# Preparing sums of weight blocks in pairs and earlier, in a hybrid attention and mixture-of-experts layer

## The chip, the cores and the metric

The kernel runs on one core of a Trainium2 chip. The metric is the device time of one execution in microseconds (us), as the median of several runs. Engines are called PE (TensorE; PEld is its weight load), DVE (VectorE), ACT (ScalarE), POOL (GpSimd) and SP (SyncE); SPq, ACTq and POOLq are the DMA issues of an engine. DMA transfers run on 16 DMA engines that all queues share: queue q1 is SP's, q10 ACT's and q0 POOL's.

## The reference

A decoder layer with 1024 tokens and a width of 1024, all in float32. `n` is the normalized input.

```python
proj = n @ w_in[l]
(q_att, c_kv, q_idx, k_idx, w_idx, r_q, r_k, r_v, r_gate, g_att, g_ret) = jnp.split(proj, points, axis=-1)
# top-256 indexed attention (8 heads) and chunkwise retention (4 heads)
y_att = att.reshape(B, S, ATT_Q_W) @ w_att_branch[l]
y_ret = (jax.nn.silu(r_gate) * ret.reshape(B, S, RET_V_W)) @ w_ret_branch[l]
mixed = jax.nn.sigmoid(g_att) * y_att + jax.nn.sigmoid(g_ret) * y_ret
h = h + mixed @ w_out[l]
# then a mixture of 16 SwiGLU experts, top 2 of one group, on rms_norm(h)
```

## The kernel before

**Products.** A float32 matrix is split into a high part (ACT's cast `hi`, line 1504) and a low remainder (POOL's subtraction `lo`, line 2632), and a product is three matmuls (lines 977 to 979). Weights stream in chunks of 128x512: SP loads a chunk into one of four `w_raw` slots once POOL's `lo` of the chunk four before has read it, ACT makes `w_hi`, POOL makes `w_lo`, PE uses both.

**Sums of blocks.** Eight matrices of 1024x1024 (groups 0 to 7: four column blocks of `w_in` for the projections, 4 and 5 the two gates, 6 and 7 `w_att` and `w_ret`) are multiplied by a seven-product scheme: the matrix is cut in four 512x512 quarters, and four of the seven products need a sum of quarters. The sums are built in DRAM (`sums_dram`), before the chunks that read them are loaded. For one group these are four copies of 1 MB (`copy_quarter` on SP for groups 0 to 3, `copy_sums` on POOL for 4 to 7), and then four accumulating transfers on POOL in three stages (`add_sums`: stage 0 adds a quarter to `m5` and one to `m7`, stage 1 adds `m5` to `m6`, stage 2 adds `m6` to `m3`). Each stage, and `copy_sums`, begins with a wait of POOL on the semaphore `sums_added`, for all of POOL's earlier sum transfers. What stands behind that wait in POOL's order waits with it.

**Order of the stages.** Input norm; key and index projections; index scores (DVE, line 2111); then the stage of the 28 projection products (`proj`, 112 chunks) in which DVE also counts for the top-256 choice (`pick`, line 2148) and converts the turned activations (`turned_n_lo`, line 2038), each in a fixed order; then retention heads, interleaved with four half products of the gates (`first_half`, chunks `ga` to `ga + 15`); the attention tiles t = 0 to 7 (8 heads each); the rest of the gate products (`m6`, `m7`, `m4`, `m5`, `m3`, 8 chunks each); the branch products; `w_out`; routing; 31 expert tiles.

**Around the change.** POOL: the sums of groups 0 and 1 are added during the index scores; those of group 2 inside the projection loop at chunks 2, 8 and 14; `means(i)` and `scales(i)` per retention head, with the `lo` calls of `first_half`; `scale_rows(t)` scales the query rows of tile t, which PE turns (`turn_q`) for the attention. Between these stand the sums of groups 4 to 6, one group at a time; group 7's stand in the loops of `m6` to `m5`. SP: in retention round i the loads of the next head (`load_head`, `load_rk`), four chunks, the gate rows `load_gate(i + 1)` and the stores `store_first(i)`. In the attention, chunks `m6` to `m6 + 3` are loaded at t == 5 after `sums_added` has reached 512 (groups 4 and 5 ready). ACT: `hi`, statistics, `out_turn(h)` and its stores to `ret_dram`, silu of the gate rows, in a fixed order. `qT_lo` of even tiles t >= 2 has its first half at `up_at`, the place of `first_out[0]`, so DVE waits for those stores at tile 2.

Of the kernel before, what the change touches and what calls it, by code (L numbers as in the profile page):

```python
# [40 lines left out]
KT = D // P  # L41
HA, DH = 8, 128
# [7 lines left out]
BANK = 512  # L50
# [148 lines left out]
def program(nc, w, scratch, out):  # L199
    ctx = ExitStack()  # L200
    with ctx:
# [37 lines left out]
        NR, NH = 4, 4  # L239
# [15 lines left out]
        def r1t(name, shape, off, dt=F32):  # L255
# [41 lines left out]
        qT_hi = [r1t(f"qT_hi{i}", [P, HA, P], 2048 + i * D, F32R) for i in range(2)]  # L297

        qT_lo = [[sb(f"qT_lo{2 * i + g}", [P, 4, P], F32R, at=at) for g, at in enumerate(pair)] for i, pair in enumerate(
            [(up_at, wr_at + 4 * BANK * (NR + NH - 1)),  # L300
             (wr_at + 4 * BANK * (NR + 2 * NH - 1), r1 + 4 * 18432)])]
        qT_lo_first = [r1t(f"qT_lo_first{g}", [P, 4, P], 4096 + 3 * g * S + BANK, F32R) for g in range(2)]
        prob = [r1t(f"prob{i}", [P, S], 4096 + i * S) for i in range(4)]
# [134 lines left out]

        SUMS = {"m7": 0, "m5": 1, "m6": 2, "m3": 3}
        w_sums = scratch["sums"]  # L440
        SUMS_GATES, SUMS_BRANCH = 512, (640, 768)

        def sum_rows(g, name):
            at = (4 * g + SUMS[name]) * BANK
# [283 lines left out]
        def _(sp):  # L728
# [118 lines left out]
            for t in range(NT):  # L847
                if t + 3 < NT:
                    load_q(t + 3)
                if t == 1:  # L850
                    for u in (64, 65):
                        load_turned_n(u)
                if t == 5:
                    sp.wait_ge(sums_added, SUMS_GATES)
                    for c in range(m6, m6 + NR):
                        load_chunk(c)
                if t == 4:
                    for u in (66, 67):
                        load_turned_n(u)
                if t == NT - 1:  # L860
                    bk.wait_read(sp, ("lg", HA * (NT - 1) - 1))
                    for c in range(m6 + NR, m6 + NR + NH - 1):
                        load_chunk(c)
                for g in range(2):
                    bk.wait_read(sp, ("pv", t, g))
                sp.dma_start(att_dram.rearrange("(h p) s -> p h s", p=P)[:, :, t * P:(t + 1) * P],
                             aT[t % 2][:]).then_inc(att_stored[t % 2], 16)
# [16 lines left out]
                    row = (4 * q0 + c % 4) * P  # L884
                    sp.dma_start(a_raw[at][:], src[row:row + P, q1 * BANK:(q1 + 1) * BANK]).then_inc(raw_in[at], 16)
            for c in range(m6 + KT, number["wo0"] * KT):
                if c == branch_at + NQ // 2:
                    sp.wait_ge(sums_added, SUMS_BRANCH[1])
                load_chunk(c)
                if c == m6 + KT + 3:  # L890
                    sp.wait_ge(first_in, 32)
                    for i in range(2):
                        sp.dma_start(sig[2 * i][:, :, 0:BANK], kept_rows[2 * i + 1]).then_inc(first_in, 16)
                if c == gb + 24:
                    sp.wait_ge(gate_in, 16 * HR + 32)
                    sp.wait_ge(t_lo, 64 + 8)
                    load_sum(0, 0)
                if c == branch_at - 8:
                    for i in range(2):
                        sp.wait_ge(ret_stored[i], 32 * HR)  # L900
                    sp.wait_ge(sums_added, SUMS_BRANCH[0])
                if 0 <= c - branch_at + 4 < NQ:
                    load_turned(c - branch_at + 4)
            for c in range(number["wo0"] * KT, len(chunks)):
# [587 lines left out]
        def _(act):  # L1492
# [266 lines left out]
            for m in range(STEPS + LAG + 4):  # L1759
                if m < STEPS:  # L1760
                    t, h = divmod(m, HA)
                    if m == 7 * HA:
                        for c in range(m6, m6 + NH - 1):
                            hi(c)
                    if m in LATE_AT:
                        turned_n_hi(NPC + LATE_AT.index(m))
                    nk = (t + 1) * P
                    bk.wait_read(act, ("lg", m))
                    A(prob[h % 4][:, :nk], prob[h % 4][:, :nk], ACT.Exp, bias=small[:, 128 + h:129 + h],
                      scale=-1.0, accum_out=small[:, 144 + h:145 + h]).then_inc(ex_done, 1)  # L1770
# [234 lines left out]
        def _(dve):  # L2005
# [238 lines left out]
            keep_first(0)  # L2244
            def out_qT(t, g):

                if (t, g) == (2, 0):
                    dve.wait_ge(first_stored[0], 16 * 8)
                if (t, g) == (1, 1):
                    for i in range(2):  # L2250
                        dve.wait_ge(ret_stored[i], 32 * HR)
                dve.wait_ge(kq_hi_done, 2 + 2 * t + g + 1)
                name = ("qT", t, g)
                bk.read(V.tensor_tensor((qT_lo[t % 2] if t else qT_lo_first)[g][:].rearrange("p h q -> p (h q)"), bank(name),
                                        qT_hi[t % 2][:, 4 * g:4 * g + 4, :].rearrange("p h q -> p (h q)").bitcast(F32), ALU.subtract), name)
# [355 lines left out]
        def _(pool):  # L2611
# [14 lines left out]
            def lo(c):  # L2626

                if c >= len(chunks):
                    return
                width = width_of(c)  # L2630
                pool.wait_ge(hi_ready, c + 1)
                G.tensor_tensor(w_lo[c % NH][:, :width], split_from(c)[:, :width], w_hi[c % NH][:, :width].bitcast(F32),  # L2632
                                ALU.subtract).then_inc(lo_ready, 1)
# [15 lines left out]
            rstd(small[:, 40:48], small[:, 24:32], NT, DI, (kv_rstd, 1))  # L2649
            def add_sums(stage, groups):  # L2650

                done = 64 * groups[0] if groups[0] < 4 else 128 * groups[0] - 192
                if stage == 0:
                    if groups[0] < 4:
                        pool.wait_ge(sums_in, 64 * (groups[0] + 1))
# [25 lines left out]
            rstd(small[:, 56:64], small[:, 48:56], NT, DH, (k_rstd, 1))  # L2681
            add_sums(1, (1,))
            add_sums(2, (1,))

            pool.wait_ge(rest_in, 16)

# [22 lines left out]
                rstd(small[:, 120:128], small[:, 112:120], NT, DV, (o_rstd, 1))  # L2709
                pool.wait_ge(o_rstd, h + 1)  # L2710

            adds_at = {2: (0, (2,)), 8: (1, (2,)), 14: (2, (2,)), 36: (0, (3,)), 44: (1, (3,)), 52: (2, (3,))}
            for c in range(NPC):
                lo(proj_at + c + NH - 1)
                if c in adds_at:
# [3 lines left out]
            for i in range(4):  # L2719
                c = ga + 4 * i + NH - 1  # L2720
                means(i)
                lo(c)
                scales(i)
                for x in range(1, 4 if i < 3 else 1):
                    lo(c + x)
                if i == 2:
                    scale_rows(0)
            scale_rows(1)
            copy_sums((4,))
            for t in range(2, NT):  # L2730
                scale_rows(t)
                if t < 5:
                    add_sums(t - 2, (4,))
                elif t == 5:
                    copy_sums((5,))
                elif t == 6:
                    add_sums(0, (5,))
                    add_sums(1, (5,))
            add_sums(2, (5,))
            copy_sums((6,))  # L2740
            for stage in range(3):
                add_sums(stage, (6,))
            for c in range(m6, m6 + NH - 1):
                lo(c)
            pool.wait_ge(p_done, STEPS)
            def rstd2(g):
                gs = slice(4 * g, 4 * g + 4)
# [2 lines left out]
                seq(G.tensor_tensor(small[:, 288:296][:, gs], small[:, 280:288][:, gs], small[:, 296:304][:, gs], ALU.add))  # L2750
                rstd(small[:, 288:296][:, gs], small[:, 288:296][:, gs], 4, D, (h_rstd, 1))
            for b in blocks[m6 // KT:number["wo1b"]]:
                for k in range(KT):
                    lo(number[b[0]] * KT + k + NH - 1)
                    if k == 4 and b[0] in REST[:4]:
                        stage = REST.index(b[0])
                        if stage == 0:
                            copy_sums((7,))
                        else:
                            add_sums(stage - 1, (7,))  # L2760
            for k in range(KT):
                lo(number["wo1b"] * KT + k + NH - 1)
                if k == 3:
# [101 lines left out]
```

## Time and profile before

| what | us |
|---|---|
| median of 3 runs | 1506.74 (1501.48 to 1508.51) |
| the profiled execution | 1501.48, its span 1499.4 |
| PE busy | 1392.6 (93% of the span) |
| DVE busy | 1121.6 (75%) |
| ACT busy | 870.6 (58%) |
| POOL busy | 670.5 (45%) |
| mean granted TensorE clock | 0.959 |

All times in the rows are us from the start of the span. A clock of 1.00 is 2.4 GHz, 0.50 is 1.2 GHz. The stages: index scores to 163, projections to 489, retention with the first gate products to 600, attention to 774, gate and branch products to about 1020, the rest after that.

### The profile page before, as it was taken

To read this page: it belongs to the slowest core of one execution; us is meant where nothing else is said; L and a number is where in the kernel's file an instruction comes from. 1 tells how busy PE (TensorE), PEld (TensorE's weight loads), DVE (VectorE), ACT (ScalarE), POOL (GpSimd) and SP (SyncE) were. 2 spreads that over 40 slices of the span, in tenths; PEclk is the share of its full clock that TensorE was granted. 3 is DMA by queue.
4 is the path that set the end of the run, shared out by engine and by line. 5 is a ranking of instruction groups with operands and counts; after the bars stand their busy time and mean duration, and the time that the engine had idled before them with its cause. 6 is when DMAs were issued, how large, how long until landed. Compare 5 with 4: busy or idle time off the path is not lost.

```text
span 1499.4 us, 19630 instructions
## 1 busy us (share of the span) xinstructions
PE 1392.6 (93%) x6518; PEld 1138.9 (76%) x6518; DVE 1121.6 (75%) x1581; ACT 870.6 (58%) x1528; POOL 670.5 (45%) x474
## 2 busy tenths in 40 slices
PE   6999989999999897799997999999998599999995
PEld 6887878888877786567765888887886488888884
DVE  6828999999999844666623557888744699998994
ACT  5238634345852776666732546363345388888884
POOL 4621354545452634221113545555332457665654
PEclk9997999999999998799998999999999599999998
DMA  5997798895854575979839876674346898989895
GB/s 192 365 241 148 181 300 278 207 315 170 295 156 159 192 274 185 253 204 234 181 107 326 206 213 215 197 247 133 111 153 220 304 295 207 309 233 353 269 281 77
DMA packets 153363, 336.74 MB, mean 225 GB/s; under 512 B 14896, under 2 KB 32688, under 8 KB 149040
## 3 DMA queue, kind: packets, MB, share of 16 engines
q1 hardware_dynamic: 111904, 227.49, 44.5%
q0 software_dynamic: 28496, 82.85, 25.8%
q10 hardware_dynamic: 12864, 25.17, 4.5%
q8 instruction: 52, 0.85, 0.2%
q14 instruction: 47, 0.39, 0.1%
HBM read 323.92 MB, written 125.83 MB: 300 GB/s over the span
## 4 chain that ended last, share of the span: by engine, by line
PE 59%; DVE 22%; DMA 6%; ACT 5%; issue 4%; POOL 2%; SPq 1%; ACTq 0%; DVEq 0%; POOLq 0%
PE ps L977 16%; PE ps L979 16%; PE ps L978 16%; DVE hits L2148 7%; PE ps L1298 4%; DVE dist L2111 2%; DVE n_lo L2038 2%; PE ps L1288 2%; PE ps L1432 2%; DMA e_raw<-in_w_up 1%; DMA w_raw<-in_w_in 1%; DVE e_lo L2570 1%; DVE top_change L2165 1%; DVE half_p L2041 1%; DMA f_sum<-turned_dram 1%
## 5 line engine op out<-in xcount | busy, mean ns | idle before, releaser
L2632 POOL TENSOR_TENSOR w_lo<-w_raw,w_hi 128x512 fp32r<-128x512 f32 (+1 forms) x264 | 383.4, 1474 | 445.3 <-ACT w_hi L1504 444.7
L1504 ACT CAST w_hi<-w_raw 128x512 fp32r<-128x512 f32 (+1 forms) x264 | 161.3, 616 | 308.8 <-PE ps L979 246.1
L977 PE MATMUL ps<-n_hi,w_hi 128*128 128x512 f32 x624 | 247.9, 397 | 19.2 <-POOL w_lo L2632 16.7
L978 PE MATMUL ps<-n_lo,w_hi 128*128 128x512 f32 x624 | 246.0, 394 | 0.0
L979 PE MATMUL ps<-n_hi,w_lo 128*128 128x512 f32 x624 | 245.6, 394 | 0.0
L2570 DVE TENSOR_TENSOR e_lo<-e_raw,e_hi 128x2048 fp32r<-128x2048 f32 x93 | 213.1, 2295 | 23.6 <-ACT e_hi L1944 23.0
L977 PE MATMUL ps<-w_hi,n_hi 128*128 128x512 f32 (+1 forms) x528 | 202.9, 384 | 10.2 <-DVE n_lo L2038 5.5
L979 PE MATMUL ps<-w_hi,n_lo 128*128 128x512 f32 (+1 forms) x528 | 201.1, 381 | 0.0
L978 PE MATMUL ps<-w_lo,n_hi 128*128 128x512 f32 (+1 forms) x528 | 200.9, 380 | 0.0
L1944 ACT CAST e_hi<-e_raw 128x2048 fp32r<-128x2048 f32 x93 | 177.7, 1914 | 33.9 <-DMA e_raw<-in_w_up 17.5
L2794 POOL DMA_INDIRECT out<-e_y,dest x62 | 138.7, 2237 | 101.3 <-DMA out<-e_y,dest 75.3
L2148 DVE TENSOR_SCALAR_CACHE_REDUCE hits<-dist,top_bound 128x384 uint8<-128x384 f32 (+2 forms) x192 | 171.7, 941 | 0.5
L977 PEld LDWEIGHTS ps<-n_hi,w_hi 128*128 128x128 f32 x624 | 119.0, 191 | 47.9 <-POOL w_lo L2632 19.0
L979 PEld LDWEIGHTS ps<-n_hi,w_lo 128*128 128x128 f32 x624 | 119.0, 191 | 25.2
L978 PEld LDWEIGHTS ps<-n_lo,w_hi 128*128 128x128 f32 x624 | 118.9, 191 | 24.8 <-issue 0.2
L977 PEld LDWEIGHTS ps<-w_hi,n_hi 128*128 128x128 f32 x528 | 99.7, 189 | 30.9 <-issue 8.3
L979 PEld LDWEIGHTS ps<-w_hi,n_lo 128*128 128x128 f32 x528 | 99.6, 189 | 18.3
L978 PEld LDWEIGHTS ps<-w_lo,n_hi 128*128 128x128 f32 x528 | 99.7, 189 | 17.7
L977 PE MATMUL ps<-e_hi,x_hi 128*128 128x512 f32 x248 | 101.0, 407 | 2.9 <-DVE x_lo L2574 2.4
L979 PE MATMUL ps<-e_hi,x_lo 128*128 128x512 f32 x248 | 97.9, 395 | 0.0
L978 PE MATMUL ps<-e_lo,x_hi 128*128 128x512 f32 x248 | 97.6, 394 | 0.0
L2274 DVE CUSTOM_DVE_ANT_0 prob<-ps,dist 128x128 f32<-128x128 f32 (+7 forms) x64 | 48.4, 756 | 34.8 <-PE ps L979 32.4
(287 smaller groups left out, 2669.0 us busy)
## 6 DMA issues: line engine op xcount, KB each, us to landing
w_raw<-sums_dram SPq DMA_DIRECT2D x128, 256.0 KB, 3.9
e_raw<-in_w_gate SPq DMA_DIRECT2D x64, 512.0 KB
e_raw<-in_w_up SPq DMA_DIRECT2D x64, 512.0 KB
e_raw<-in_w_down SPq DMA_DIRECT2D x32, 1024.0 KB
w_raw<-in_w_in SPq DMA_DIRECT2D x80, 256.0 KB, 5.4
sums_dram<-in_w_in POOLq DMA_DIRECT2D x20, 1024.0 KB, 11.0
sums_dram<-in_w_in SPq DMA_DIRECT2D x16, 1024.0 KB, 10.5
sums_dram<-sums_dram POOLq DMA_DIRECT2D x16, 1024.0 KB, 8.3
```

The source lines that it names most:

```text
L977: mm(out, a[0], b[0], start=first, stop=False, skip_group_check=skip)
L978: mm(out, a[0], b[1], start=False, stop=False, skip_group_check=skip)
L979: return mm(out, a[1], b[0], start=False, stop=last, skip_group_check=skip)
L1288: last = tr(bank(name)[:, kt % 4 * P:(kt % 4 + 1) * P], prob[h % 4][:, kt * P:(kt + 1) * P], ident)
L1298: last = mm(bank(name), kvu[:, kt, DH:2 * DH], pT[:, kt, g], start=kt == 0, stop=kt == t)
L1504: nc.scalar.copy(w_hi[c % NH][:, :width], split_from(c)[:, :width]).then_inc(hi_ready, 1)
L1944: nc.scalar.copy(split_at(e_hi, i, j)[:], e_raw[i.buffer][j][:]).then_inc(ehi_done[j], 1)
L2148: seq.mark(V.tensor_scalar(hits[i % 2][:, :(t + 1) * P], scores(t), bounds(i), None, op, ALU.add, accum_out=sums[:, i:i + 1]))
L2274: bk.read(V.tensor_tensor_reduce(out=prob[h % 4][:, :nk], in0=ps[:, c:c + nk], in1=dist[:, tile_off(t):tile_off(t) + nk], scale=-(2.0 ** - ...
L2570: V.tensor_tensor(split_at(e_lo, i, j)[:], e_raw[i.buffer][j][:], split_at(e_hi, i, j)[:].bitcast(F32), ALU.subtract).then_inc(elo_done[j], 1)
L2632: G.tensor_tensor(w_lo[c % NH][:, :width], split_from(c)[:, :width], w_hi[c % NH][:, :width].bitcast(F32), ALU.subtract).then_inc(lo_ready, 1)
L2794: G.indirect_dma_start(out=out_halves, out_offset=bass.IndirectOffsetOnAxis(ap=dest[j][:, n:n + 1], axis=0), in_=e_y[i.buffer][:, j * BANK ...
```

## The change

It moves the sums of groups 2 and 4 to 7 earlier, and treats 4 with 5 and 6 with 7 as pairs (eight copies at once, and twice the transfers in each stage); it frees `up_at` of `qT_lo` and uses `w_raw[3]` for it; and it loads and casts the first three `m6` chunks at tiles 3 and 5 in place of four at 5 and three at 7.

```diff
-            [(up_at, wr_at + 4 * BANK * (NR + NH - 1)),
+            [(wr_at + 4 * BANK * (NR - 1), wr_at + 4 * BANK * (NR + NH - 1)),
-        SUMS_GATES, SUMS_BRANCH = 512, (640, 768)
+        SUMS_GATES, SUMS_BRANCH = 512, 768
...
-                if t == 5:
+                if t == 3:
                     sp.wait_ge(sums_added, SUMS_GATES)
-                    for c in range(m6, m6 + NR):
+                    for c in range(m6, m6 + NR - 1):
                         load_chunk(c)
...
-                    for c in range(m6 + NR, m6 + NR + NH - 1):
+                    for c in range(m6 + NR - 1, m6 + NR + NH - 1):
                         load_chunk(c)
...
-                if c == branch_at + NQ // 2:
-                    sp.wait_ge(sums_added, SUMS_BRANCH[1])
...
-                    sp.wait_ge(sums_added, SUMS_BRANCH[0])
+                    sp.wait_ge(sums_added, SUMS_BRANCH)
...
-                    if m == 7 * HA:
+                    if m == 5 * HA:
                         for c in range(m6, m6 + NH - 1):
                             hi(c)
...
-                if (t, g) == (2, 0):
-                    dve.wait_ge(first_stored[0], 16 * 8)
...
-                done = 64 * groups[0] if groups[0] < 4 else 128 * groups[0] - 192
+                done = 64 * groups[0] if groups[0] < 4 else 128 * groups[0] - 128
...
             add_sums(1, (1,))
             add_sums(2, (1,))
+            for stage in range(3):
+                add_sums(stage, (2,))
...
-            adds_at = {2: (0, (2,)), 8: (1, (2,)), 14: (2, (2,)), 36: (0, (3,)), 44: (1, (3,)), 52: (2, (3,))}
+            adds_at = {36: (0, (3,)), 44: (1, (3,)), 52: (2, (3,))}
...
+                if i == 0:
+                    copy_sums((4, 5))
                 if i == 2:
                     scale_rows(0)
+                if i >= 2:
+                    add_sums(i - 2, (4, 5))
             scale_rows(1)
-            copy_sums((4,))
             for t in range(2, NT):
                 scale_rows(t)
-                if t < 5:
-                    add_sums(t - 2, (4,))
-                elif t == 5:
-                    copy_sums((5,))
-                elif t == 6:
-                    add_sums(0, (5,))
-                    add_sums(1, (5,))
-            add_sums(2, (5,))
-            copy_sums((6,))
-            for stage in range(3):
-                add_sums(stage, (6,))
+                if t == 2:
+                    add_sums(2, (4, 5))
+                if t == 4:
+                    copy_sums((6, 7))
+                if t >= 6:
+                    add_sums(t - 6, (6, 7))
             for c in range(m6, m6 + NH - 1):
                 lo(c)
+            add_sums(2, (6, 7))
...
             for b in blocks[m6 // KT:number["wo1b"]]:
-                for k in range(KT):
-                    lo(number[b[0]] * KT + k + NH - 1)
-                    if k == 4 and b[0] in REST[:4]:
-                        stage = REST.index(b[0])
-                        if stage == 0:
-                            copy_sums((7,))
-                        else:
-                            add_sums(stage - 1, (7,))
+                ahead(b[0])
```

## Rows read from the trace of the kernel before

**Rows 1.** The page, chain that ended last, by engine.
```profile
PE 59%; DVE 22%; DMA 6%; ACT 5%; issue 4%; POOL 2%; SPq 1%; ACTq 0%; DVEq 0%; POOLq 0%
```

**Rows 2.** Timeline of PE after the attention: start, duration, line; idle before it, releaser.
```profile
798.12 0.80 PE L977 MATMUL ps<-n_hi,w_hi 128*128 128x512 f32 x1 [4.66 <-POOL w_lo L2632]
809.56 0.79 PE L977 MATMUL ps<-n_hi,w_hi 128*128 128x512 f32 x1 [6.00 <-POOL w_lo L2632]
```

**Rows 3.** Timeline of POOL at the same place.
```profile
806.34 1.88 POOL L2673 DMA_DIRECT2D sums_dram<-in_w_ret  x3 [7.66 <-issue]
```

**Rows 4.** Windows there: PE, PEld, DVE, ACT, POOL busy; granted clock; DMA share, GB/s.
```profile
800.00:802.00 2.00, 2.00 (x6) 1.61 (x5) 1.50 (x3) 0.00 (x0) 0.00 (x0) 0.50 1.02 250
...
814.00:816.00 2.00, 2.00 (x10) 1.64 (x10) 0.00 (x0) 0.00 (x0) 0.00 (x0) 1.00 1.06 309
```

**Rows 5.** Timeline of POOL, index scores and start of the projections.
```profile
119.57 1.01 POOL L2658 DMA_DIRECT2D sums_dram<-in_w_in  x1 [7.37 <-DMA sums_dram<-sums_dram]
...
134.40 0.88 POOL L2663 DMA_DIRECT2D sums_dram<-sums_dram  x1 [9.53 <-DMA sums_dram<-in_w_in]
142.35 0.82 POOL L2667 DMA_DIRECT2D sums_dram<-sums_dram  x1 [7.07 <-DMA sums_dram<-sums_dram]
162.57 4.72 POOL L2632 TENSOR_TENSOR w_lo<-w_raw,w_hi 128x512 fp32r<-128x512 f32 x3 [19.41 <-ACT w_hi L1504]
```

**Rows 6.** Timeline of PE, first matmul of the fourth projection chunk.
```profile
166.29 0.39 PE L977 MATMUL ps<-n_hi,w_hi 128*128 128x512 f32 x1
```

**Rows 7.** Timeline of DVE, conversion of the ninth chunk's activations.
```profile
178.13 0.68 DVE L2038 TENSOR_TENSOR n_lo<-t_raw,n_hi 128x512 fp32r<-128x512 f32 x1
```

**Rows 8.** Windows of the projections, columns as in rows 4.
```profile
160.00:180.00 20.00, 20.00 (x90) 16.58 (x89) 19.62 (x35) 10.98 (x19) 11.29 (x9) 1.00 0.88 223
140.00:500.00 360.00, 344.17 (x1529) 282.81 (x1528) 349.58 (x646) 188.42 (x415) 167.45 (x123) 0.98 0.75 229
```

**Rows 9.** Timeline of POOL in the retention stage.
```profile
516.04 2.79 POOL L2632 TENSOR_TENSOR w_lo<-w_raw,w_hi 128x512 fp32r<-128x512 f32 x2 [1.38 <-ACT w_hi L1504]
...
569.61 1.89 POOL L2697 TENSOR_TENSOR qrow<-qrow,small 128x1024 f32<-128x1024 f32 x1
...
586.28 1.90 POOL L2697 TENSOR_TENSOR qrow<-qrow,small 128x1024 f32<-128x1024 f32 x1
588.12 2.78 POOL L2673 DMA_DIRECT2D sums_dram<-in_w_in  x4
```

**Rows 10.** Timeline of SP's issues in the retention stage.
```profile
521.38 0.38 SPq L788 DMA_DIRECT2D gate<-proj_dram  x1
```

**Rows 11.** Timeline of ACT in the retention stage and at attention tile 0.
```profile
539.17 0.62 ACT L1504 CAST w_hi<-w_raw 128x512 fp32r<-128x512 f32 x1 [3.62 <-DMA w_raw<-in_w_in]
...
603.95 0.57 ACT L1717 CAST qT_hi<-ps 128x512 fp32r<-128x512 f32 x1
```

**Rows 12.** Timeline of PE in the retention stage.
```profile
546.13 2.21 PE L1227 MATMUL ps<-rqT,rkT 128*128 128x128 f32 x16 [0.40 <-ACT ro L1689]
```

**Rows 13.** DMA queues from 519 to 542: packets, MB, share of 16 engines.
```profile
q1 hardware_dynamic: 3517, 5.24, 68.8%
```

**Rows 14.** DMA queues from 588 to 612.
```profile
q0 software_dynamic: 1088, 4.19, 54.7%
```

**Rows 15.** DMA queues from 812 to 816, copies beside chunk loads.
```profile
q0 software_dynamic: 255, 0.98, 85.1%
q1 hardware_dynamic: 124, 0.24, 19.2%
```

**Rows 16.** DMA queues from 656 to 660, copies beside a store and a load.
```profile
q1 hardware_dynamic: 1102, 0.82, 61.6%
q0 software_dynamic: 147, 0.54, 44.4%
```

**Rows 17.** Timeline of DVE, the same eight instructions for heads 2 and 3.
```profile
559.60 2.67 DVE L2134 TENSOR_SCALAR ro<-ro,small 128x256 f32<-128x256 f32 x8 [3.66 <-POOL small L2620]
...
586.24 4.41 DVE L2134 TENSOR_SCALAR ro<-ro,small 128x256 f32<-128x256 f32 x8 [16.56 <-POOL small L2620]
```

## The prediction

> **What bounds the kernel now.** I read the page's chain first: PE and DVE carry 81% of it between them, DMA 6%, POOL 2% [rows 1]. A change that only moves POOL's transfers can matter in two ways: POOL stands in a wait while PE needs a `w_lo` or scaled rows, or its transfers slow a load that stands in the chain. So I looked in the timelines for the places where the sums stand today and where they go, and asked at each what PE and ACT wait for, and then in the DMA queues window by window for how POOL's queue and SP's share the engines.
>
> The reader is to see four places. After the attention PE idles twice, 4.66 and 6.00 us, both times for a `w_lo` [rows 2]; before the second, POOL stood 7.66 us inside the issue of group 7's copies [rows 3]. After an idle time of this size the clock is at its lower level for some us, and is back at 814 [rows 4]. In the index scores POOL has 19.41 us free between its last stage of group 1 and its next `lo` [rows 5]. In the projections PE is busy 344 and DVE 350 of 360 us [rows 8]: neither has room. In the retention stage the load of chunk `ga + 8` ends an idle time of ACT [rows 11], and what follows in ACT's order (silu, casts, `out_phase2`) is what PE waits for at 546 [rows 12]: no slack behind that load.
>
> **Part 1, group 2 earlier.** Its three stages now stand ahead of the `lo` calls of the projections. Stage 2 of group 1 is issued at 142.35 and lands 7.95 us later, as the stage before it did (134.40 to 142.35), at 150.3. Then stage 0: from its first issue to the next stage 14.83 us (119.57 to 134.40), so stage 1 is issued at 165.1, stage 2 at 173.1, and POOL is free at 173.9 [rows 5]. The `lo` of the fourth chunk starts at 162.57 now; it becomes 11.3 us late. It is ready at 173.9 + 4.72/3 = 175.5. PE begins that chunk at 166.29 [rows 6], so PE stalls 9.2 us. A chunk of 12 matmuls takes 20 / 90 x 12 = 2.7 us [rows 8]; with some 5 us at the lower clock behind the stall, where work takes twice as long, another 2.7: PE is 12 late. DVE's conversion at 178.13 [rows 7] needs the fifth chunk used, today at 166.29 + 2 x 2.7 = 171.7, then at 183.7, plus ACT's cast: about 184.5, so DVE stands 6 us. The rest of PE's delay goes into its own idle 16 us of the stage, but DVE is busy 97% and has little to give back. I take **+6**; bounds 0 (DVE's counting is elastic and closes the gap) and +12 (nothing is made good).
>
> **Part 2, eight copies at retention round 0.** They are issued when POOL's `lo` calls end, 516.04 + 2.79 = 518.8 [rows 9], at 0.7 us each [588.12, 2.78 for four, rows 9], so POOL itself is back before it is needed. But 2.6 us later SP issues the gate rows (521.38) [rows 10], then `store_first(0)`, head 3's loads and chunk `ga + 8`, 4.25 MB in one queue, and the last lands at 539.17 [rows 11]. Four copies take 54.7% of 24 us = 13.1 us of all engines [rows 14], eight 26.3. SP's queue takes 68.8% of 23 us = 15.8 us [rows 13], of which about 2 are later chunks: 13.8 up to `ga + 8`. Beside large copies the chunk loads get a fifth of the engines, 19.2% against 85.1% [rows 15]. At that share the copies end after 26.3 / 0.85 = 31 us, at about 551, SP's queue has had 6 of its 13.8 us, and `ga + 8` lands at 551 + 7.8 = 559: **+20**. Bounds: where a store and a load of small rows ran beside copies, SP's queue got 61.6% [rows 16]; 13.8 / 0.616 = 22.4, or +9 only. With all copies ahead of it: 26.3 less the head start of 2.6, +24. I take +20, as rows 15 have chunk loads and both queues full. Behind a PE idle time of this length comes the lower clock, +2.5 as above.
>
> The Trainium skill (DMA: Bandwidth & Descriptors, Queues, rings and completion order) says that each DMA engine takes turns between the queues, a packet at a time. The counts of rows 15, 255 against 124, don't show even turns. By even turns all 2,176 copy packets would still go ahead of the some 3,000 of SP's queue, and the term would be near its upper bound.
>
> **Part 3, the adds of groups 4 and 5.** Stage 0 (four transfers) is issued at 571.5, after `scale_rows(0)` [rows 9]; a pair takes 14.8 us [rows 5], four about 28, so POOL stands at stage 1 until about 600 instead of running `scale_rows(1)` at 586.28 [rows 9]. That row block ends at about 602; ACT casts the turned rows at 603.95 [rows 11]: just in time. And `scale_rows(1)` no longer runs beside DVE's eight `ro` instructions, which took 4.41 us beside it and 2.67 without [rows 17]: -1.7 in front of PE's turn. The copies of group 4 leave the stores of the last head alone, but the adds take their place. I take **0** for all of part 3, between -3 and +6 (the adds land late, `turn_q` of tile 1 waits).
>
> The Trainium skill (SBUF — State Buffer, Who interferes with whom) says that DVE and POOL share a port pair which one instruction holds alone; rows 17 agree. By it alone part 3 would be -1.7.
>
> **Part 4, the copies of groups 6 and 7, their adds.** Issued in tile 4 and after 6 and 7, done by about 745. The attention keeps as many copies as now (eight), so I take 0. The `lo` calls of `m6` come at about 725, 50 us before PE needs them.
>
> **Part 5, group 7 leaves the `m6` to `m5` loops.** The 6.00 us of PE [rows 2] go, and with them the lower clock behind it: 809.56 to about 813.2 is 3.6 us at half speed [rows 4], so 1.8. **-7.8**. The first idle time (4.66) stays, it hangs on 4 MB of SP's own loads. What is next: PE is busy throughout from 810 on and nothing there gets faster.
>
> **At no cost:** `qT_lo` in `w_raw[3]`, the dropped DVE wait (stores of 595, needed about 630), three chunks loaded and cast two tiles earlier (0.6 us of ACT each), one wait of SP for two. Without that cover, each would cost its own us or less.
>
> **Sum:** 6 + 20 + 2.5 + 0 - 7.8 = +20.7. The profiled execution took 1501.48, so 1522.2. It is the fastest of the three; the median is 5.3 higher. With half to all of that, 1525 to 1527; I say 1525.
>
> **Rivals.**
> - *Even sharing, small loss.* SP's queue gets 60% as in rows 16, and DVE closes part 1's gap: 9 + 1 - 7.8 + 0 = +2, 1504 to 1509. For it: gate and `rv` rows are short, as the loads in rows 16. Against: rows 15.
> - *Faster: the copies cost nothing.* The loads ahead of `ga + 8` go first or the copies start late, and only the gains count: -7.8 - 1.7 = -9.5, 1492 to 1497. It decides if `ga + 8` is less than 3 us late and part 1 costs nothing. Against: the head start of 2.6 us, and rows 12.
> - *POOL blocked longer.* The issue wait of rows 3 comes with eight copies or four adds outstanding and stands in front of `means(1)` or `means(3)`: some 10 us more, +31, 1533 to 1538.
> - *No gain after the attention.* The 6 us turn into a wait for a late load there: +28, 1530 to 1535.
>
> **Chances:** the forecast 0.50, even sharing 0.17, faster 0.10, POOL blocked 0.18, no gain 0.05. The range 1504 to 1545 leaves out the faster case and the tails. This kernel's runs tell 0.5% (7.5 us) from no change: slower 0.73, same 0.17, faster 0.10.
>
> **What would show it.** PE idle about 9 us at 166, for `w_lo`. Eight copies at about 525 (all is 6 later), ACT idle some 20 us for the chunk load, PE idle as long before the retention head 3. In the windows there, q0 above 70% and q1 below 30%. No PE idle at `m7`, one of 4 to 5 us left before it. The prediction is wrong if the chunk load lands within 10 us of its time, or if POOL stands in `copy_sums` long enough to be the releaser itself.

## The result and the profile after

The changed kernel took 1546.24 us (median of 4 runs, 1545.61 to 1551.66) beside 1507.40 for the kernel before: ratio 1.0274, 95% interval 1.0239 to 1.0309. Timed again beside later experiments it was 1.0245 (1.0220 to 1.0271). So it is 37 to 41 us slower, where 18 were forecast; the forecast range ended at 1545. Its profiled execution took 1538.81 us (span 1536.7); like before's it is faster than the median.

The page's chain, the row that answers to [rows 1]: DMA's share went from 6 to 13%, POOL's from 2 to 4%.

```profile
PE 62%; DMA 13%; DVE 10%; issue 5%; POOL 4%; ACT 4%; SPq 1%; ACTq 0%; DVEq 0%; POOLq 0%
```

**Where the time went.** Four milestones mark the same work in every version: POOL's last step on S_QR ahead of the retention (S_QR are the columns with the factors that `scale_rows` uses), the first instruction of `scales(3)`, the attention's last store, and the end. The first three in the kernel after, from the timelines of POOL (twice) and SP:

```profile
512.81 0.33 POOL L2691 TENSOR_TENSOR small<-small,cst 128x64 f32<-128x64 f32 x1
...
625.89 0.20 POOL L2615 TENSOR_SCALAR small<-small 128x8 f32<-128x8 f32 x1 [3.93 <-ACT junk L1694]
...
822.42 0.37 SPq L866 DMA_DIRECT2D att_dram<-aT  x1
```

Before, they are at 505.54, 584.29 and 775.11. The stretches between them, for all the versions of this study (one profiled execution each; us):

| version | to S_QR | retention | attention | rest |
|---|---|---|---|---|
| before | 505.5 | 78.8 | 190.8 | 724.3 |
| after | 512.8 | 113.1 | 196.5 | 714.3 |
| after again (e13) | 516.1 | 113.5 | 198.5 | 714.0 |
| e1 part 1 alone | 511.7 | 77.1 | 191.8 | 724.8 |
| e2 eight copies early | 510.2 | 101.9 | 188.8 | 725.7 |
| e3 four copies early | 513.1 | 89.7 | 188.0 | 730.2 |
| e4 after, one more copy | 520.1 | 102.2 | 201.9 | 720.6 |
| e5, e12 group 7's copies | 509.8, 510.4 | 78.5, 78.7 | 191.2, 190.6 | 718.3, 713.4 |
| e6 after, adds and copies late | 513.2 | 100.8 | 189.4 | 713.9 |
| e7 after without part 1 | 514.2 | 113.8 | 200.1 | 714.2 |
| e8 copies by ACT | 513.8 | 96.1 | 188.2 | 725.0 |
| e9 after, adds alone late | 510.3 | 101.3 | 231.2 | 713.7 |
| e10 after, copies alone late | 510.7 | 112.9 | 187.3 | 713.7 |
| e11 groups 6, 7 paired | 512.6 | 79.0 | 189.5 | 723.0 |
| e14 after, one small transfer | 513.2 | 101.7 | 205.5 | 716.0 |
| e15 after, copies split | 514.5 | 112.3 | 188.9 | 716.1 |

The first column needs care: e2, e3, e5, e8, e11 and e12 have nothing changed ahead of S_QR, and reach it at 509.8 to 513.8, against 505.5 in the profiled run of before. So after's +7.3 there is mostly scatter. The middle columns repeat within a few us.

**Part 1.** Timeline of POOL after, the rows that answer to [rows 5], then PE and DVE:

```profile
167.89 0.81 POOL L2659 DMA_DIRECT2D sums_dram<-sums_dram  x1 [13.30 <-DMA sums_dram<-in_w_in]
176.67 0.80 POOL L2663 DMA_DIRECT2D sums_dram<-sums_dram  x1 [7.97 <-DMA sums_dram<-sums_dram]
177.22 5.22 POOL L2628 TENSOR_TENSOR w_lo<-w_raw,w_hi 128x512 fp32r<-128x512 f32 x4
```
```profile
178.82 0.79 PE L975 MATMUL ps<-n_hi,w_hi 128*128 128x512 f32 x1 [11.80 <-POOL w_lo L2628]
```
```profile
186.41 0.69 DVE L2036 TENSOR_TENSOR n_lo<-t_raw,n_hi 128x512 fp32r<-128x512 f32 x1 [12.66 <-ACT n_hi L1607]
```

Both stalls are there and longer than forecast (9.2 and 6); how little is left of them in the end, e1 shows.

**Part 2.** The timelines of POOL and ACT in the retention stage: eight copies at 526.0, then the load of chunk `ga + 8` holds ACT for 26.73 us where it was 3.62 [rows 11].

```profile
526.02 5.09 POOL L2669 DMA_DIRECT2D sums_dram<-in_w_in  x8
```
```profile
569.52 0.62 ACT L1502 CAST w_hi<-w_raw 128x512 fp32r<-128x512 f32 x1 [26.73 <-DMA w_raw<-in_w_in]
```

PE waits behind ACT for 22.38 us, as forecast ahead of the retention of head 3:

```profile
574.37 2.17 PE L1218 MATMUL ps<-cst,rkT 128*128 128x128 f32 x8 [22.38 <-ACT ro L1687]
```

Part of the load's delay is spent before it is issued. SP stands in one issue for 17.80 us, so the four chunk loads behind it go out at 559.71 in place of 527.91. Timeline of SP before, then after, the same instruction:

```profile
525.65 2.23 SPq L780 DMA_DIRECT2D rkT<-proj_dram  x1
```
```profile
541.87 17.80 SPq L780 DMA_DIRECT2D rkT<-proj_dram  x1
```

The DMA queues from 540 to 544, and from 548 to 552 (packets, MB, share):

```profile
q0 software_dynamic: 272, 1.04, 83.2%
q1 hardware_dynamic: 273, 0.28, 20.9%
q10 hardware_dynamic: 24, 0.05, 3.1%
```
```profile
q0 software_dynamic: 209, 0.82, 55.0%
q10 hardware_dynamic: 209, 0.38, 26.0%
q1 hardware_dynamic: 214, 0.33, 22.5%
```

In the first window the copies' queue and SP's moved equal numbers of packets, in the second all three queues did. The bytes are not equal: in the first, SP's packets are about 1 KB, the copies' 4 KB. SP's queue gets a fifth of the engines, as forecast, but with even turns and small packets.

**Parts 3 and 4.** POOL's timeline from round 3 on. Ahead of `means(3)` it stands 13.88 us inside the issue of the second add, and ahead of the sixth row block, `scale_rows(5)`, 27.18 us inside the issue of the eighth copy. A wait of this kind, `<-issue`, is called an issue wait below: nothing else that the profile shows holds the engine.

```profile
600.55 1.89 POOL L2695 TENSOR_TENSOR qrow<-qrow,small 128x1024 f32<-128x1024 f32 x1
602.38 1.11 POOL L2654 DMA_DIRECT2D sums_dram<-in_w_in  x1
617.38 1.04 POOL L2655 DMA_DIRECT2D sums_dram<-in_w_in  x1 [13.88 <-issue]
...
636.74 1.73 POOL L2659 DMA_DIRECT2D sums_dram<-sums_dram  x2 [8.90 <-DMA sums_dram<-in_w_in]
637.92 2.48 POOL L2695 TENSOR_TENSOR qrow<-qrow,small 128x1024 f32<-128x1024 f32 x1
...
674.37 2.54 POOL L2669 DMA_DIRECT2D sums_dram<-in_w_att  x4
676.87 1.88 POOL L2669 DMA_DIRECT2D sums_dram<-in_w_ret  x3
705.93 0.64 POOL L2669 DMA_DIRECT2D sums_dram<-in_w_ret  x1 [27.18 <-issue]
706.57 3.76 POOL L2695 TENSOR_TENSOR qrow<-qrow,small 128x1024 f32<-128x1024 f32 x2
```

And PE, who waits for both: first for the `w_lo` behind the adds, later for the row block behind the copies.

```profile
622.02 0.79 PE L975 MATMUL ps<-n_hi,w_hi 128*128 128x512 f32 x1 [4.54 <-POOL w_lo L2628]
632.92 3.67 PE L1259 MATMUL ps<-cst,ro 128*128 128x128 f32 x16 [5.85 <-DVE ro L2135]
...
708.54 1.11 PE L983 MATMUL ps<-cst,qrow 128*128 128x128 f32 x4 [6.88 <-POOL qrow L2695]
```

The row block had a second reason to be late. SP issued its load behind the copies, at 679.42, and it landed 24.7 us later, at about 704.1 (4.7 us in e10, where the copies come later). So POOL could have scaled the block some 2 us earlier than it did, not 27.

```profile
679.42 0.74 SPq L795 DMA_DIRECT2D qrow<-proj_dram  x1
```

**Part 5.** Of the two idle times of [rows 2], one is left, and "rest" is 10.0 us shorter than before:

```profile
845.14 0.79 PE L975 MATMUL ps<-n_hi,w_hi 128*128 128x512 f32 x1 [4.36 <-POOL w_lo L2628]
```

In the two profiled runs: +7.3 (mostly scatter) +34.3 +5.7 −10.0 = +37.3.

### The profile page after: what moved, and what is told of

Same layout as the page of the kernel before. It is cut to its first block, busy times and chain, and to the rows that moved or that the text cites. A ratio compares the mean times of both kernels' runs of the same rounds, so it can differ in the third digit from the quotient of the medians.

```text
span 1536.7 us, 19629 instructions
## 1 busy us (share of the span) xinstructions
PE 1392.8 (91%) x6518; PEld 1140.7 (74%) x6518; DVE 1101.8 (72%) x1581; ACT 871.6 (57%) x1528; POOL 674.0 (44%) x474
## 4 chain that ended last, share of the span: by engine, by line
PE 62%; DMA 13%; DVE 10%; issue 5%; POOL 4%; ACT 4%; SPq 1%; ACTq 0%; DVEq 0%; POOLq 0%
PE ps L975 17%; PE ps L977 17%; PE ps L976 17%; DMA sums_dram<-in_w_in 3%; PE ps L1296 3%; DMA sums_dram<-sums_dram 3%; DVE hits L2146 2%; PE ps L1430 2%; PE ps L1286 1%; POOL w_lo L2628 1%; DMA t_raw<-turned_dram 1%; DMA e_raw<-in_w_up 1%; DMA w_raw<-in_w_in 1%; DVE n_lo L2036 1%; DMA ret_dram<-rT_out 1%
## 5 line engine op out<-in xcount | busy, mean ns | idle before, releaser
L2566 DVE TENSOR_TENSOR e_lo<-e_raw,e_hi 128x2048 fp32r<-128x2048 f32 x93 | 213.0, 2293 | 23.2 <-ACT e_hi L1942 23.1
```

The lines of the kernel that those rows point to most:

```text
L2566: V.tensor_tensor(split_at(e_lo, i, j)[:], e_raw[i.buffer][j][:], split_at(e_hi, i, j)[:].bitcast(F32), ALU.subtract).then_inc(elo_done[j], 1)
```

## The experiments

**e1: part 1 alone.** On the kernel before:

```diff
             add_sums(2, (1,))
+            for stage in range(3):
+                add_sums(stage, (2,))
-            adds_at = {2: (0, (2,)), 8: (1, (2,)), 14: (2, (2,)), 36: (0, (3,)), 44: (1, (3,)), 52: (2, (3,))}
+            adds_at = {36: (0, (3,)), 44: (1, (3,)), 52: (2, (3,))}
```

> The kernel before, with part 1 alone: group 2's three stages ahead of the projections. Theory (the sum of the milestones in the two traces): the delay of 7.3 us that the copies' issue and the first S_QR scale showed after the change comes from here, through a PE stall at the fourth projection chunk and a wait of DVE behind it; the kernel is 6 to 8 us slower (ratio 1.004 to 1.005), with PE idle at about 170 for a w_lo of POOL. Rival (elastic): DVE's counting work closes the gap by the end of the projections; within 1 us of before. If it is above 10 us, nothing is made good.

1.0018 (0.9996 to 1.0041), 12 runs against 23: +2.7 us, between nothing and 6. PE idles 10.40 and DVE 11.29 us, and nearly all of it is made good by S_QR. The rival is nearer than the theory.

**e2 and e3: part 2 alone, whole and half.** On the kernel before; e3 moves group 4 only.

```diff
+                if i == 0:
+                    copy_sums((4, 5))
                 if i == 2:
                     scale_rows(0)
             scale_rows(1)
-            copy_sums((4,))
...
-                elif t == 5:
-                    copy_sums((5,))
```

> The kernel before, with the copies of groups 4 and 5 (eight, 8 MB) in retention round 0 and nothing else of the change; the adds of group 4 stay where they are, behind scale_rows(2). Theory: the chunk load of round 3 lands some 23 us late behind the copies, ACT idles about 25 us for it, the kernel is 18 to 23 us slower (ratio 1.012 to 1.015); the long issue wait of POOL falls behind scale_rows(1) and costs nothing. Rival (the loss is made by the blocked POOL, not by the load): the load is late but the kernel is under 10 us slower.

> Half the dose of the run before: only group 4's four copies (4 MB) in retention round 0. By a delay in proportion to the bytes ahead of SP's queue: 9 to 12 us slower (ratio 1.006 to 1.008), ACT idle about 15 us at the chunk load. Rival (a threshold: the four copies end, after some 15 us, before the queue's last and largest loads start): under 3 us slower. Rival (any copies in the queue cost the same, by order and not by bytes): near the 20 us of the full dose.

e2: 1.0152 (1.0119 to 1.0185), +22.9 us. e3: 1.0072 (1.0050 to 1.0095), +10.9. The retention stretch grew by 23.1 and 10.9 us: 2.7 to 2.9 us for each MB ahead of the loads, about in proportion. ACT idled 25.71 and 14.93 us for the chunk load. The rivals are out: the blocked POOL of e2 (under 10 us), the threshold and the order of e3. In e2 the queues from 536 to 548:

```profile
q0 software_dynamic: 773, 2.97, 65.9%
q1 hardware_dynamic: 772, 0.87, 21.0%
q10 hardware_dynamic: 405, 0.76, 16.4%
```

**e4 and e14: one more transfer in POOL's queue.** On the kernel after; 1 MB in e4, 32 KB in e14 (with `[0:16]` on both sides). A wait for `pad_in` stands ahead of the copies in tile 4.

```diff
             for stage in range(3):
                 add_sums(stage, (2,))
+            G.dma_start(sum_rows(7, "m7"), quarter(7, 0, 0)).then_inc(pad_in, 16)
```

> The kernel after, with one more transfer of POOL (a copy of 1 MB, into rows that a later copy writes again) right behind group 2's adds; everything else as after. It moves every later transfer of POOL's queue by one place. Theory: POOL's issue wait of 13.88 us inside the second add of groups 4 and 5 comes from the place in the queue (a limited number of outstanding or a wrap of it) and not from the engines' load; moved by one copy, the wait falls on another issue, before or behind that add, and is of another length; if it falls on the copies of round 0 or on an issue with nothing outstanding, means(3) comes 10 us earlier and the kernel gains 8 to 11 us against after (ratio against before 1.020 to 1.022). Rival (the wait stands for the engines being full, whatever the place): the wait stays at the second add, 13 to 15 us, and the time stays within 2 us of after's 1546 (1.026 to 1.028).

> The kernel after with one more transfer of POOL behind group 2's adds, as in the run with one more copy, but of 16 rows (32 KB) instead of 512 (1 MB). If the place of the issue wait goes by the number of transfers, both waits of after (13.88 and 27.18 us) are gone as with the large one, and the time is 4 to 10 us under after's. If it goes by what each transfer takes up in the queue (its rows or packets), the waits stay inside the second add of groups 4 and 5 and the eighth copy of groups 6 and 7, and the time is within 3 us of after's.

e4: 1.0203 (1.0170 to 1.0235). e14: 1.0185 (1.0156 to 1.0213), beside 1.0245 for after measured with it. In both, both issue waits are gone. POOL in e14:

```profile
601.87 1.90 POOL L2697 TENSOR_TENSOR qrow<-qrow,small 128x1024 f32<-128x1024 f32 x1
603.71 1.12 POOL L2655 DMA_DIRECT2D sums_dram<-in_w_in  x1
604.46 1.46 POOL L2656 DMA_DIRECT2D sums_dram<-in_w_in  x1
...
640.37 1.71 POOL L2660 DMA_DIRECT2D sums_dram<-sums_dram  x2 [23.54 <-DMA sums_dram<-in_w_in]
641.54 4.31 POOL L2697 TENSOR_TENSOR qrow<-qrow,small 128x1024 f32<-128x1024 f32 x2
...
703.62 1.89 POOL L2697 TENSOR_TENSOR qrow<-qrow,small 128x1024 f32<-128x1024 f32 x1 [26.21 <-DMA qrow<-proj_dram]
```

So these issue waits belong to a place in POOL's order of transfers, not to full engines alone, and 32 KB remove them as well as 1 MB: bytes don't set them. Retention is 11 us shorter, as expected. But 5 to 9 us come back in the attention: `scale_rows(1)` still stands behind the wait for stage 1, which ends 38.5 us after `scale_rows(0)` in e14 and 36.2 in after. PE, which is there earlier now, waits 13.53 us for that row block, where after shows no wait for it. Later it still waits for the row block behind the copies:

```profile
644.07 1.12 PE L984 MATMUL ps<-cst,qrow 128*128 128x128 f32 x4 [13.53 <-POOL qrow L2697]
...
705.57 1.11 PE L984 MATMUL ps<-cst,qrow 128*128 128x128 f32 x4 [4.64 <-POOL qrow L2697]
```

In both places two blockers stood in line, and taking one away mostly uncovered the other. In the retention they are the issue wait and the wait for stage 1. At the sixth row block they are the issue wait and the block's own load: without the issue wait of 27.18 us POOL idles 26.21 us for that load, and PE still waits 4.64 us (3.77 in e4), against 6.88 in after and 4.91 in e13. The issue wait there is worth about 2 us at most.

**e6, e9 and e10: POOL's list written otherwise.** On the kernel after. e6 moves the adds of groups 4 and 5 and the copies of 6 and 7; e9 only the adds, e10 only the copies.

```diff
-                if i >= 2:
-                    add_sums(i - 2, (4, 5))
...
-                if t == 2:
-                    add_sums(2, (4, 5))
-                if t == 4:
-                    copy_sums((6, 7))
-                if t >= 6:
-                    add_sums(t - 6, (6, 7))
+                if t < 5:
+                    add_sums(t - 2, (4, 5))
+                if t == 6:
+                    copy_sums((6, 7))
+            for stage in range(2):
+                add_sums(stage, (6, 7))
```

> The kernel after, with POOL's list in the retention and the attention written otherwise: the adds of groups 4 and 5 stand behind scale_rows(2), (3) and (4), the copies of groups 6 and 7 behind scale_rows(6), their adds behind the last scale_rows; parts 1, 2 and 5 as after. Theory (the place of POOL's transfers ahead of means(3) and scale_rows is what the prediction took at 0 and what costs): scales(3) comes 10 to 11 us earlier, scale_rows(1) is not held by the wait for stage 1, the attention loses its extra 6 us, and the kernel is 14 to 18 us faster than after: 1528 to 1532, ratio 1.014 to 1.017. Rival (the engines are full with the copies and adds, and the order of POOL's list only moves the same wait): within 4 us of after, ratio 1.025 to 1.028.

> The kernel after, with only the adds of groups 4 and 5 moved behind scale_rows(2), (3) and (4); the copies of groups 6 and 7 stay in tile 4. The run with both moved was 24 us faster than after. Theory (most of that is part 3: the issue wait of 13.88 us ahead of means(3) and the wait for stage 1 ahead of scale_rows(1)): 16 to 22 us faster than after, ratio 1.013 to 1.017, and the rest belongs to the copies in tile 4. Rival (part 4, the 27.18 us inside the copies, is the larger share): 5 to 12 us faster, ratio 1.019 to 1.024.

> The kernel after, with only the copies of groups 6 and 7 moved behind scale_rows(6), and their adds behind the last scale_rows; the adds of groups 4 and 5 stay in the retention as after. Theory (part 4 costs the 6.88 us that TensorE waited for a scaled row block behind the copies): 3 to 7 us faster than after, ratio 1.0225 to 1.0255. Rival (part 4 is the larger share of the 24 us): 10 us faster or more, ratio under 1.021. If neither this run nor the one before it comes near its share, the two waits cover one another.

e6: 1.0116 (1.0086 to 1.0147), 24 us under after's first measurement, 19 under its second, and near the parts 1, 2 and 5 alone (2.7 + 22.9 − 10.0 = 15.6; measured 17.5). e10: 1.0158 (1.0123 to 1.0193), 13 to 17 under after: the rival's number, part 4 is the larger share. Moving the copies takes away both blockers of the sixth row block, its late load and the issue wait, so e10 does not tell them apart. e9: 1.0356 (1.0317 to 1.0395), 12 to 17 *over* after, which neither theory had. Its timeline says why: stage 2 was issued at 678.07, so the copies first waited for it to land, then went through the 24 us of the eighth copy, all ahead of `scale_rows(5)`:

```profile
678.07 1.72 POOL L2663 DMA_DIRECT2D sums_dram<-sums_dram  x2 [10.43 <-DMA sums_dram<-sums_dram]
692.30 2.53 POOL L2669 DMA_DIRECT2D sums_dram<-in_w_att  x4 [12.51 <-DMA sums_dram<-sums_dram]
694.80 1.87 POOL L2669 DMA_DIRECT2D sums_dram<-in_w_ret  x3
720.61 0.64 POOL L2669 DMA_DIRECT2D sums_dram<-in_w_ret  x1 [23.94 <-issue]
```
```profile
723.22 1.11 PE L983 MATMUL ps<-cst,qrow 128*128 128x128 f32 x4 [35.24 <-POOL qrow L2695]
```

With the copies at the same place of the list as in after, PE's wait for this block goes from 6.88 to 35.24 us, only because what stands ahead of them is over later. Here it is POOL's order alone: the block's load was issued at 665.73, ahead of the copies, and landed 15.6 us later, 40 us before POOL came to it. e9 shows that transfers in POOL's list can hold a row block, and that the price is not a fixed term: it is how late the block behind them gets.

**e15: the copies split.** On the kernel after, group 6 copied in tile 4, group 7 behind `scale_rows(6)`.

```diff
                 if t == 4:
-                    copy_sums((6, 7))
+                    copy_sums((6,))
+                if t == 6:
+                    copy_sums((7,), 512)
```

> The kernel after with the copies of group 6 in tile 4 as there, those of group 7 behind scale_rows(6), their adds behind the last scale_rows. The order of POOL's transfers is that of after. Theory (what costs in part 4 is POOL standing inside the eighth copy until the outstanding ones have landed, ahead of scale_rows(5)): the wait moves behind scale_rows(6) with three or four copies outstanding, about 10 to 14 us long, TensorE waits for no row block, and the time is that of the version with all eight moved, ratio 1.0145 to 1.0175. Rival (four copies beside the attention's loads are enough to hold a row block): halfway or nearer to after, 1.020 or more.

The profile is as the theory has it: the issue wait is 12.43 us, behind `scale_rows(6)`, no wait of PE for a row block, attention 188.9. The time, 1.0227 (1.0197 to 1.0258), is the rival's: 3 us under after as measured with it, though its retention and attention are within 2 us of e10's. The profile and the time don't agree, and the run settles nothing. It has four copies ahead of the row block's load, which landed after 16.3 us.

**e7: the change without part 1.** `adds_at` as before, no adds of group 2 ahead of the projections.

> The kernel after, with part 1 undone: group 2's stages at the projection chunks 2, 8 and 14 as before. Theory (part 1 by itself measured 2.8 us, between -0.6 and 6.2): 0 to 6 us faster than after, 1540 to 1545, ratio 1.0225 to 1.0265; no idle time of PE at 178. Rival (part 1 costs the 7.3 us by which the copies of round 0 were later in the profiled run of after): 7 us faster or more, under 1539, ratio under 1.0215.

1.0223 (1.0195 to 1.0252), 3 to 8 us under after: between the two expectations, with e1 on the theory's side.

**e8: the eight copies by ScalarE.** As e2, but the transfers are issued from ScalarE's queue:

```diff
+                if i == 0:
+                    act.wait_ge(sums_added, 256)
+                    for g in (4, 5):
+                        for name, r, q in (("m7", 0, 0), ("m5", 1, 0), ("m6", 0, 0), ("m3", 0, 1)):
+                            act.dma_start(sum_rows(g, name), quarter(g, r, q)).then_inc(sums_in, 16)
```

> The kernel before with the eight copies of groups 4 and 5 in retention round 0, as in the run with only these copies, but issued by ScalarE into its own DMA queue, behind the casts of that round. Theory (the engines serve the queues by packets, and the bytes of the copies go through ahead of the loads whoever issues them): the load of round 3 is late by 20 us or more, ratio 1.013 to 1.017. Rival (GpSimd's software queue is what crowds SP's queue out; two hardware queues share evenly): half of it, 8 to 12 us slower, ratio 1.005 to 1.009.

1.0128 (1.0100 to 1.0156), 19 us. The number is just under the theory's and far from the rival's, the reason is not the theory's: ScalarE stood in the issue of its last four copies, and the chunk load held it only 0.50 us afterwards.

```profile
524.49 18.00 ACTq L1758 DMA_DIRECT2D sums_dram<-in_w_in  x4
542.54 0.47 ACT L1689 ACTIVATE ro<-ps,cst 128x256 f32<-128x256 f32 x1 [17.78 <-issue]
```

The queues from 536 to 548 take turns here too, 1,320 packets to 1,322, so the even turns are not special to GpSimd's queue:

```profile
q10 hardware_dynamic: 1320, 2.61, 63.6%
q1 hardware_dynamic: 1322, 1.71, 40.7%
```

**e5, e12, e11: the gain of part 5 by itself.** On the kernel before. e5 and e12 are one kernel:

```diff
             for c in range(m6, m6 + NH - 1):
                 lo(c)
+            copy_sums((7,))
             pool.wait_ge(p_done, STEPS)
...
-                        if stage == 0:
-                            copy_sums((7,))
-                        else:
+                        if stage:
                             add_sums(stage - 1, (7,))
```

e11 instead copies and adds groups 6 and 7 together behind the last `scale_rows`, and leaves only `lo` calls in the `m6` to `m5` loops.

> The kernel before, with one thing of the change in another form: group 7's four copies are issued at the end of POOL's attention list, ahead of its wait for p_done, instead of between the lo calls of m7; its adds stay in the m7, m4 and m5 loops. Theory (part 5 of the prediction, by itself): POOL no longer stands in the copies' issue while PE wants a w_lo; PE's idle time of 6.00 us goes, with the lower clock behind it: 7 to 10 us faster, about 1498 (ratio 0.9935 to 0.9955), faster than both kernels. Rival (the late w_lo follows its chunk's load, not the issue wait): PE stands as long at the same chunk for the load, within 2 us of before. Second rival: the copies now run beside SP's own 4 MB behind the attention and make the first idle time longer; within 2 us of before or slower.

> The same kernel as in the run that moved group 7's four copies alone (0.9953), beside the version above on the same chip: 0.993 to 0.998 if that gain holds.

> The kernel before, with the last part of the change alone: the copies of groups 6 and 7 go together behind the attention's last scale_rows, their stage 0 ahead of the m6 calls and stages 1 and 2 behind them, and the m6 to m5 loops are lo calls alone; nothing is earlier in the index scores, the retention or the loads. Theory (the stretch behind the attention took 724.3 us before, 718.3 with group 7's copies alone moved, 714.3 in after): 8 to 11 us faster than before, about 1498 to 1499 at before's median of 1507.5 (ratio 0.9925 to 0.995), 1 to 4 us faster than the version with the copies alone moved. Rival (the issue wait of some 26 us inside eight copies in a row, and the adds behind it, hold the lo calls of m6): TensorE waits for w_lo at m6, within 3 us of before or slower.

e5: 0.9953 (0.9930 to 0.9976). e12: 0.9955 (0.9932 to 0.9977). Both measurements have it 7 us faster than before, and it beats both kernels: 1498.85 and 1497.37 us. PE's 6.00 us at the second chunk are gone in e12; in e5 idle times of 2.19 and 4.21 are left. e11: 0.9998 (0.9976 to 1.0020), no gain. Its last adds were issued at 784.81, beside SP's loads behind the attention, and PE idled once, for long:

```profile
811.88 0.79 PE L977 MATMUL ps<-n_hi,w_hi 128*128 128x512 f32 x1 [12.48 <-POOL w_lo L2632]
```

The rival had the place, a `w_lo` of `m6`, but not the cause: POOL was past its adds and waited 18.67 us for ACT's `w_hi`, and ACT waited for a load of SP that the adds ran beside, 20.11 us where before it was 12.29.

```profile
809.35 0.62 ACT L1830 CAST n_hi<-f_sum 128x512 fp32r<-128x512 f32 x1 [20.11 <-DMA f_sum<-turned_dram]
```

In this form part 5 gained nothing where its last adds ran beside these loads; in after, where it did gain, they are over before them (last adds at 757.49, last store of the attention at 822.42).

**e13: the kernel after again.**

> The kernel after, unchanged, timed in more runs beside the variants below: 1.024 to 1.031 if its first measurement holds. It fixes the shares: with 1.0158 for the copies of tile 4 moved alone and 1.0116 with the adds moved too, part 4 would be worth 12 to 20 us and part 3 about 6.

1.0245 (1.0220 to 1.0271), 1541.66 us.

## Why the prediction was wrong

**The step that failed is "I take 0" for part 3 and again for part 4.** The runs put 19 to 24 us there (after against e6). The rest of the sum, 6 + 20 + 2.5 − 7.8 = 20.7, has its counterpart in e6, which measured 17.5. What stood in the two places is work of POOL for others behind a wait of POOL, and a load of SP behind the copies; the prediction had priced neither.

- *Part 1, +6:* measured 2.7 (−0.6 to 6.2). The stalls were under-estimated (11.80 and 12.66 us), their recovery more so; the lower bound, "DVE's counting is elastic and closes the gap", was nearer.
- *Part 2, +20 and +2.5 for the clock:* 22.9 alone. The size was right. After PE's idle time of 22.38 us the granted clock was 0.50 from 574 to 578, 0.84 to 580 and then 1.00, by an estimate 2 us lost. The reason was half right: rows 15 were read as uneven turns, but in after and e2, with eight copies ahead of SP's loads, the packets came out even (272 to 273, 773 to 772). Why rows 15 and 16 differ, no view shows; a queue that was at times empty would do it. The Trainium skill (DMA: Bandwidth & Descriptors, Queues, rings and completion order) says that an engine takes turns between queues by the packet; these counts agree. By that rule the prediction had put the term near its upper bound, +24, and e2's 22.9 is near it. Not forecast was that SP would stand 17.80 us in an issue.
- *Part 3, 0:* 6.4 us by the times (e10 against e6, whose intervals overlap), 10 by the stretches. Two terms failed. The four adds were costed at 28 us until stage 1; they took 34.4 (602.38 to 636.74), and 36.7 in e14, where no issue wait was among them, so "just in time" was late. And the issue wait, 13.88 us, stood ahead of `means(3)`. It was in the rivals and not in the sum; without it the retention is 11 us shorter (e4, e14). The small gain did come: the eight `ro` instructions took 2.67 us beside no `scale_rows`, against 4.41 [rows 17].
- *Part 4, 0:* 13 to 17 us by the times (after and e13 against e10), 9 to 11 by the stretches. The reason given was "the attention keeps as many copies as now". That counts traffic. What mattered is that eight in one place stand ahead of one row block, in two ways: its load lands 24.7 us after its issue, behind the copies, and POOL cannot issue the eighth copy for 27.18 us. The first alone still costs PE a wait of 3.77 and 4.64 us (e4, e14); both together cost 4.91 and 6.88 (e13, after). With the lower clock behind it (0.50 and 0.56 from 708 to 712, some 1.6 us by an estimate) the wait of after comes to 8.5 us. That covers its longer attention stretch, 9.2 us, but not the 13 to 17 of the times; where the rest lies is not shown.
- *Part 5, −7.8:* −10.0 in the stretch behind the attention, −7 with group 7's copies alone moved (e5, e12). Right in place and near in size, though not by itself: with the pairs behind the attention's last `scale_rows` the gain is gone (e11).
- *At no cost:* no wait of after's trace was found for it.

Of the rivals, *POOL blocked longer* (+31) had the issue wait and one of its two places, and was given 0.18. One of the prediction's own signs of being wrong came true: POOL stood in `copy_sums` (27.18 us) and was the releaser of PE. The trace of before had shown the wait twice, 7.66 us [rows 3] and this one among group 5's copies:

```profile
659.38 1.24 POOL L2673 DMA_DIRECT2D sums_dram<-in_w_in  x2 [8.25 <-issue]
```

The first of them was the very reason for part 5's gain. A wait that a change removes in one place was assumed not to form in the places where the change puts the same transfers.

**Open.** What sets the place of the issue wait: it goes by neither bytes (e14) nor the number of transfers alone (it stands ahead of POOL's 27th and 42nd transfer before, of the 26th and 40th after). How the 19 to 24 us divide: times and stretches differ by some 5 us, the late load and POOL's issue wait were never taken apart in the time, and e15 went against its own profile.

## What to carry to other kernels

A list of one engine that holds both transfers and small work for others is a queue in which every issue can block: cost each transfer in it as "what stands behind, and how late may that be", not by its bytes or its issue time. Where a trace shows a wait inside an issue, expect that it may form wherever several transfers are outstanding; put large copies behind the small work that another engine waits for (e5, e6, e10). A large copy issued just ahead of loads that an engine waits for delays them by most of its own length: 2.7 to 2.9 us per MB in e3 and e2, against 3.3 us of all engines per MB by rows 14. Before an engine's own order is blamed for late work, look when that work's input landed: in after, POOL stood 27.18 us in an issue, and the row block behind that issue landed only about 2 us before the wait was over.

## What the runs showed of the hardware

- A queue of 4 KB packets beside one of 1 KB packets, in after from 540 to 544: 272 packets to 273, and 83.2% of the engines to 20.9%.
- POOL's issue waits of 13.88 and 27.18 us vanish with one more transfer of 32 KB, issued at 174 us (e14).
- Issues of the hardware queues block their engines too: ScalarE for 17.78 us behind the last four of eight 1 MB copies (e8), and SP for 17.80 us in one issue in after, which took 2.23 before.
- Eight copies of 1 MB ahead of a load of 512 KB: it landed 24.7 us after its issue in after, 4.7 in e10 without them ahead.
